# Output to up units of a hybrid block: where one low part, one residual add and the first two up units stand in the order

**Trace summary.** One profiled execution on the slowest core, in us unless ns is written; L12 is line 12 of the kernel. 1 busy time (PEld: TensorE's weight loads), 2 busy tenths in 40 slices (PEclk: granted clock), 3 DMA queues, 4 the chain that ended last, 5 costly groups with the idle time before them and its releaser, 6 DMA issues.

```text
span 402.0 us, 6531 instructions; the slowest of 8 cores (400.5 to 402.0 us)
## 1 busy us (share of the span) xinstructions
PE 386.8 (96%) x2298; PEld 337.8 (84%) x2298; DVE 270.5 (67%) x562; ACT 265.5 (66%) x450; POOL 176.1 (44%) x146
## 2 busy tenths in 40 slices
PE   5899999999999999999998999999999999999993
PEld 5899978888798989878787988888888888888882
DVE  2826999797899999968558767777677223322324
ACT  3567869889887875489645877777777343343334
POOL 4596382678788888400002433222332332224224
PEclk9699999999999999999999999999999999999998
DMA  7964596444444411345852676566556756676622
GB/s 198 323 208 151 196 293 205 152 159 156 160 151 165 154 57 52 108 155 165 306 165 99 181 241 208 175 193 207 182 187 185 196 195 186 193 199 206 170 93 105
DMA packets 20186, 71.17 MB, mean 177 GB/s; under 512 B 2249, under 2 KB 2458, under 8 KB 20154
## 3 DMA queue, kind: packets, MB, share of 16 engines
q1 hardware_dynamic: 20154, 70.75, 55.9%
HBM read 69.69 MB, written 1.05 MB: 176 GB/s over the span
## 4 chain that ended last, share of the span: by engine, by line
PE 74%; DVE 10%; ACT 7%; DMA 3%; issue 3%; POOL 2%; SPq 0%; POOLq 0%; ACTq 0%; DVEq 0%
PE acc L112 16%; PE acc L114 16%; PE acc L113 16%; PE acc L1922 14%; PE acc L1926 7%; ACT w_hi L698 2%; DVE w_lo L1078 2%; DMA first_raw<-first 2%; POOL w_lo L545 2%; DMA w_raw<-w_units 1%; DVE acc L1066 1%; PE acc L1905 1%; ACT junk L753 1%; ACT xn_hi L743 1%; DVE acc L1235 1%
## 5 line engine op out<-in xcount | busy, mean ns | idle before, releaser
L698 ACT ACTIVATE w_hi<-w_raw 128x1024 fp32r<-128x1024 f32 x94 | 99.0, 1056 | 62.2 <-PE acc L114 53.3
L1078 DVE TENSOR_TENSOR w_lo<-w_raw,w_hi 128x1024 fp32r<-128x1024 f32 x65 | 80.7, 1248 | 71.9 <-ACT w_hi L698 71.1
L545 POOL TENSOR_TENSOR w_lo<-w_raw,w_hi 128x1024 fp32r<-128x1024 f32 x29 | 72.4, 2497 | 128.3 <-ACT w_hi L698 128.3
L1922 PE MATMUL acc<-hT,w_hi 128*128 128x512 f32 x240 | 60.1, 392 | 0.0
L1066 DVE SCALAR_TENSOR_TENSOR acc<-u_sb,const_cols,acc 128x256 f32<-128x256 f32 x116 | 50.7, 481 | 0.0
L112 PE MATMUL acc<-w_hi,ff_hi 128*128 128x512 f32 x128 | 49.8, 389 | 0.0
L113 PE MATMUL acc<-w_lo,ff_hi 128*128 128x512 f32 x128 | 49.8, 389 | 0.0
L114 PE MATMUL acc<-w_hi,ff_lo 128*128 128x512 f32 x128 | 49.8, 389 | 0.0
L1922 PEld LDWEIGHTS acc<-hT,w_hi 128*128 128x128 f32 x240 | 43.2, 189 | 7.7
L572 POOL TENSOR_TENSOR xt_lo<-xt_raw,xt_hi 128x1024 fp32r<-128x1024 f32 x13 | 31.2, 2403 | 14.8 <-ACT xt_hi L735 14.7
L580 POOL TENSOR_TENSOR xn_lo<-xn_raw,xn_hi 128x1024 fp32r<-128x1024 f32 x14 | 33.9, 2424 | 7.2 <-ACT xn_hi L743 7.2
(11 more groups left out here) (255 smaller groups left out, 852.1 us busy)
## 6 DMA issues: line engine op xcount, KB each, us to landing
w_raw<-w_units SPq DMA_DIRECT2D x94, 512.0 KB, 4.3
xt_raw<-x_tr SPq DMA_DIRECT2D x14, 512.0 KB, 3.7
xn_raw<-x_nat SPq DMA_DIRECT2D x14, 512.0 KB, 3.3
first_raw<-first SPq DMA_DIRECT2D x2, 560.0 KB, 7.7
own_nat<-x_nat SPq DMA_DIRECT2D x2, 512.0 KB, 13.5
h_sb<-x_nat SPq DMA_DIRECT2D x2, 512.0 KB, 8.8
out<-hn SPq DMA_DIRECT2D x4, 256.0 KB, 2.3
first_raw<-first SPq DMA_DIRECT2D x3, 280.0 KB, 9.0
```

Of the source, the lines that this page charges most:

```text
L545: nc.gpsimd.tensor_tensor(w_lo[:, slot, :], w_raw[:, slot, :], w_hi[:, slot, :].bitcast(F32), ALU.subtract).then_inc(w_lo_ok[slot], 1)
L698: nc.scalar.activation(w_hi[:, slot, :], w_raw[:, slot, :], ACT.Copy).then_inc(w_hi_ok, 1)
L1078: nc.vector.tensor_tensor(w_lo[:, slot, :], w_raw[:, slot, :], w_hi[:, slot, :].bitcast(F32), ALU.subtract).then_inc(w_lo_ok[slot], 1)
L1922: nc.tensor.matmul(acc[:, B_UP[i % 4], :], hi[:, cols(k)], hT[:, k, :, :], start=(k == 0), stop=False, skip_group_check=True)
```

**Old kernel.**

| | us |
|---|---|
| median of 3 runs | 404.58 (404.27 to 404.59) |
| the profiled execution | 403.86 |
| its span, slowest core | 402.0 (all cores 400.5 to 402.0) |
| TensorE busy | 386.8 (96%) |
| VectorE busy | 270.5 (67%) |
| ScalarE busy | 265.5 (66%) |
| GpSimd busy | 176.1 (44%) |
| granted TensorE clock, slowest core | 0.988 |

**Reference program.**

```python
mixed = jnp.concatenate([o_gla, o_conv], axis=-1)
h = h + jnp.einsum('bse,ed->bsd', mixed, w_out[l])          # 1024 x 1024: the "out" units

hn = rmsnorm(h, norm2_g[l])
ff = jnp.square(jax.nn.relu(jnp.einsum('bsd,df->bsf', hn, w_mlp_in[l])))   # 1024 x 4096: "up"
h = h + jnp.einsum('bsf,fd->bsd', ff, w_mlp_out[l])         # 4096 x 1024: "down"
return rmsnorm(h, final_norm_g)
```

**Change tried.** Four things move, and the arithmetic stays the same. The low part of up unit 0 goes from VectorE to GpSimd, behind its two multiplies. On VectorE the last residual add (with its gain) moves ahead of the third low part of hT. On ScalarE the high part of up unit 2 moves ahead of the second square. On TensorE the half products of up units 0 and 1 become quarters, each with only its own waits, in a new order: two quarters of unit 0 and one of unit 1 stand ahead of the last transposes, and the quarters that need the low part of hT come last in each half.

```diff
     if name in ("up", "down"):
-        return i % 3 == 0 and (name, i) != ("up", 0)
+        return i % 3 == 0
...
+            w_lows(("up", 0))
 
             pool.wait_ge(h_sq, TT)
...
-            for i in range(2, FF):
+            for i in range(1, FF):
                 w_lows(("up", i))
...
             ht_high(1, 1)
+            w_high("up", 2)
             h_square(1)
-            w_high("up", 2)
...
             residual(1, 0)
-            w_lows(("up", 0))
             ht_low(0, 0)
             ht_low(0, 1)
+            residual(1, 1)
             ht_low(1, 0)
-            residual(1, 1)
             w_lows(("up", 1))
             ht_low(1, 1)
...
+            def up_quarter(i, b, w, x, half, first=False, last=False):
+
+                for k in range(4 * b, 4 * b + 4):
+                    ins = nc.tensor.matmul(acc[:, B_UP[i], cols(half, OWN)], w[:, cols(k)], x[:, k, :],
+                                           start=(first and k == 0), stop=(last and k == KT - 1),
+                                           skip_group_check=True)
+                if last:
                     ins.then_inc(w_used, 1)
 
+            def up_high(i, b):
+                pe.wait_ge(w_hi_ok, UNIT_AT["up", i] + 1)
+                pe.wait_ge(ht_hi_ok, 3 + b)
+                up_quarter(i, b, w_parts("up", i)[0], hT_hi, 0, first=(b == 0))
+
+            def up_low_w(i, b):
+                pe.wait_ge(ht_hi_ok, 3 + b)
+                up_quarter(i, b, weights("up", i)[1], hT_hi, 0)
+
+            def up_low_x(i, b):
+                pe.wait_ge(w_hi_ok, UNIT_AT["up", i] + 1)
+                pe.wait_ge(ht_lo_ok, 3 + b)
+                up_quarter(i, b, w_parts("up", i)[0], hT_lo, 1, last=(b == 1))
+
 
             pe.wait_ge(h_ok, 2)
-            up_half(0, 0)
+            up_high(0, 0)
+            up_low_w(0, 0)
+            up_high(1, 0)
             h_transposed(1, 1)
-            up_half(1, 0)
-            up_half(0, 1)
+            up_low_x(0, 0)
+            up_low_x(1, 0)
+            up_low_w(1, 0)
+            up_high(0, 1)
+            up_low_w(0, 1)
+            up_high(1, 1)
+            up_low_w(1, 1)
+            up_low_x(0, 1)
+            up_low_x(1, 1)
...
-            for i in range(1, FF):
-                if i == 1:
-                    up_half(1, 1)
-                elif i < 4:
+            for i in range(2, FF):
+                if i < 4:
                     pe.wait_ge(h_ok, i + 1)
                     up_unit(i)
```

More of the change, by code:

```diff
@@ L1889, in _ @@
             out_part(last[2], 1, 1).then_inc(w_used, 1)
[L1891 to L1908, removed]
-                    ins.then_inc(w_used, 1)
```

**Estimate beforehand.** TensorE was taken to bound the kernel except for gaps of about 1.4 us; these were to become 0.6, a gain of 0.8 us (0.5 with wider VectorE steps), giving 403.85 us, range 403.3 to 404.5.

**After the run.** New time over old: 1.006, so slower.

The changed kernel took 406.79 us (median) against 404.58 us: a ratio of 1.006, 95% interval 1.0041 to 1.0079. One run of the changed kernel (422.68 us) and one of the kernel before (420.96 us) fell in a slower state that either kernel can show, so the ratio is that of the means of the other runs, 406.83 against 404.37 us. It is slower by about 2.4 us, outside the stated range and on the side that had been given a chance of 0.05.

What follows compares the result with a forecast made beforehand.

Steps and rivals of the forecast that it cites:

- the stated range: Kernel time after the change: 403.3 to 404.5 us, around a prediction of 403.85 us.
- the side that had been given a chance of 0.05: Whole kernel: slower by over 0.2%, against 0.42 for faster by over 0.2% and 0.53 for within 0.2%.
- TensorE stands 0.57 and 0.79 us in this stretch, and most of that can be won: Before the third quarter and the last four transposes TensorE waits for VectorE's gain multiply; about 1.4 us, all that can be won.
- The sum: Up-product stretch: 1.4 us of TensorE gaps become 0.6, a gain of 0.8; 0.5 if VectorE's steps are 0.1 us wider each.
- The three small waits that were to stay: TensorE still waits 0.15 us before the last transposes, 0.2 for hT's third low part, 0.2 for unit 1's low part.
- GpSimd is done with its multiplies at 214.50 and its subtract ends at 216.9, ahead of the need: Low part of up unit 0 on GpSimd: a 2.40 us subtract ends at 216.9, before TensorE needs it at 217.27.
- VectorE goes on as before while GpSimd works: Unwritten assumption on VectorE beside GpSimd's subtract; the last add was to start near 216.85, its gain to end near 218.4.
- The way to end slower: GpSimd's subtract comes late, so the low-weight quarter, second in TensorE's order, holds everything behind; 2 us late gives 405.6 us.
- Unit 0 is released some 0.3 us later, which costs nothing: After unit 0's quarters: release some 0.3 us later, but unit 3 has over 2 us before its weights are missed.

**Why the prediction was wrong.**

The main cause of the loss, in one sentence: VectorE's first multiply by the gain, both of whose operands lie in SBUF, stood behind the subtract that the change gave to GpSimd, took 2.72 us instead of 0.69, and TensorE stood those 2.03 us as well, so that the kernel went from 404.58 to 406.79 us where 403.85 had been forecast. The "stretch" below is the time from the first weight load of the transposes of h to the first of up unit 2; it holds all that was moved. Five runs show the cause. With GpSimd's subtract held back until the multiply was done, the multiply took 0.69 us and the stretch took 9.58 us, against 11.52 to 12.56 in the changed kernel and 10.37 in the kernel before. With one operand read from PSUM (which leaves out the residual x in that quarter), and nothing else moved, it also took 0.69 us, and the kernel ran at 0.9972 (0.9959 to 0.9984) of the kernel before. With the subtract cut in two it took 1.65 us. With the subtract back on VectorE and the rest of the change kept it took 0.69 us, and the ratio was 0.9994 (0.9983 to 1.0006), so the new order costs nothing. And the move to GpSimd alone, put into the kernel before, gave 2.72 us and a ratio of 1.004 (1.0016 to 1.0065).

The account on the slowest core of the changed kernel, from its stretch of 12.56 us against 10.37 (+2.19 us; the two profiled executions are 2.28 us apart, 406.14 and 403.86):

| part | us | from |
|---|---|---|
| gain of the new order and the freed VectorE | -0.88 | 9.49 with the PSUM operand, 10.37 before |
| hold of the multiply, passed on to TensorE | +2.03 | 2.72 - 0.69; also 11.52 - 9.49 on a core at full clock |
| TensorE's clock at 1.2 GHz behind the stand | +1.04 | 12.56 - 11.52, the latter on a core of the same execution whose clock stayed full |

Point by point:

- **TensorE stands 0.57 and 0.79 us in this stretch, and most of that can be won.** Right. The sum forecast a gain of 0.8 us, and with the hold taken away by a PSUM operand the stretch was 0.88 us shorter. The three small waits that were to stay (0.15 us before the last transposes, 0.2 us for the third low part of hT, 0.2 us for the low part of unit 1) are of the right size too: in that kernel they were 0.17 us (two quarters of 0.48 us from 217.66 end at 218.62, the last transposes start at 218.79), 0.24 and 0.17 us.
- **GpSimd is done with its multiplies at 214.50 and its subtract ends at 216.9, ahead of the need.** Right: 214.24 to 216.59 on the slowest core, and 2.35 us long.
- **VectorE goes on as before while GpSimd works.** This is the step that failed, and it was never written down as a term. The sum took the first multiply by the gain at its old length and place, and priced only VectorE's work behind it. The subtract was placed by its own length alone, not by what VectorE would be running at that time; VectorE's multiply came 0.17 us after its start.
- **The way to end slower was named with the wrong victim.** It had GpSimd's subtract coming late beside VectorE's work and holding the quarter of unit 0 that needs it. Contention of the two engines was the right place to look, but GpSimd had started first and was not slowed; VectorE was, and with it a step nearer to TensorE. The case got a chance of 0.05.
- **TensorE's clock was left out.** A stand of 2.36 us was followed by a granted clock of 0.50 on six of eight cores; on the two where it stayed at 1.00 the stretch was 11.52 and 11.53 us, on the others 12.15 to 12.56. How much of the fall reaches the kernel's time is not shown: here the slowest core (span 404.0 us) was also the one with the longest stretch, but with the move to GpSimd alone the slowest core (405.5 us) had kept its clock and had a stretch of 11.54 us.
- **Unit 0 is released some 0.3 us later, which costs nothing.** The cost is right, the size is not: with the PSUM operand, where the units are released in the same new order, ScalarE took up unit 0's result 9.31 us into the stretch and 9.24 us before, so the release came about 0.07 us later. TensorE's weight loads show no idle time from 224 to 240 us.

The trace of the kernel before had shown the hold already. Two pairs of VectorE's subtracts of weights in that kernel, both operands from SBUF (timeline, VectorE):

```profile
165.23 3.71 DVE L1078 TENSOR_TENSOR w_lo<-w_raw,w_hi 128x1024 fp32r<-128x1024 f32 x2
...
172.37 2.36 DVE L1078 TENSOR_TENSOR w_lo<-w_raw,w_hi 128x1024 fp32r<-128x1024 f32 x2 [1.65 <-ACT w_hi L698]
```

And GpSimd's subtract of x at that time (timeline, GpSimd):

```profile
164.31 2.40 POOL L580 TENSOR_TENSOR xn_lo<-xn_raw,xn_hi 128x1024 fp32r<-128x1024 f32 x1 [1.49 <-ACT xn_hi L743]
```

The same pair of subtracts takes 2.36 us at 172.37, where GpSimd is idle, and 3.71 us at 165.23, where GpSimd's own subtract runs until 166.71. When the pair began, 1.48 us of it were left, and the pair takes 1.35 us more. A look at the longest, not the mean, of one form would have found this: of 65 such instructions the mean was 1248 ns, the median 1226 and the longest 2571.

The Trainium skill, page "SBUF — State Buffer", section "Who interferes with whom", says that a VectorE instruction with two SBUF inputs contends with a GpSimd instruction that reads SBUF, and that one with at most one SBUF input (outside the two-port modes) doesn't. The same page, section "SBUF: two separate sides", says that whichever of the two starts first has the port pair that they share for its whole instruction, while the other fully blocks. The runs here agree: 2.72 us with two SBUF operands, 0.69 us with one, 1.65 us when the first instruction was half as long. By that rule the loss could have been forecast. In the kernel before GpSimd was free at 214.50 and the multiply began at 214.64; a subtract of 2.40 us would have had 2.26 us left, and with the multiply's own 0.69 us that makes an estimate of 2.95 us, against 2.72 measured. The multiply ended 0.54 us behind the subtract, 0.15 us less than its own length.

Not settled: whether the change with the subtract held back is a gain over the kernel before. Its ratio was 0.9985 (0.9962 to 1.0008), while its stretch was 0.79 us shorter. Why the clock fell on some cores and not on others after the same stand is open too.

**What to carry to other kernels.**

Before an elementwise operation is moved between VectorE and GpSimd, list what the other engine runs in that time and where its operands lie: two operands in SBUF on VectorE against a GpSimd instruction that reads SBUF means that the second stands until the first has ended, here 2.03 us of a 2.35 us instruction. The cure is to order them (a wait of GpSimd for the urgent VectorE instruction gave the 2.03 us back and cost 0.09 us), to read one operand from PSUM where the value is there, or to cut the long GpSimd instruction in pieces (two pieces left 0.96 of the 2.03 us). The profile shows such a hold as busy time of VectorE, not as idle time, so compare the longest of one form with its shortest, and expect that TensorE's clock may fall behind the stand (here up to 1.04 us more).

**What the runs showed of the hardware that I had not expected.**

- A held VectorE instruction looks busy: 2.72 us against 0.69 us for the same form, with no idle time named ahead of it.
- The hold goes by instruction. Between two GpSimd subtracts back to back VectorE got its turn (its multiply took 1.65 us instead of 2.72), and GpSimd's second then stood for it: 2.97 us for the pair, 2.55 for two of the same size beside instructions with one SBUF operand.
- TensorE's clock fell to 0.50 behind a stand of 2.36 us on six cores of eight in the changed kernel and on five of eight with the move to GpSimd alone, and on none behind a stand of 1.28 us (the subtract in two pieces). Where it fell, the stretch was 0.61 to 1.04 us longer.
